# A decoder layer on eight cores: the first stage's loads taken in turn, its halves reordered, eight ada pairs fetched by two loads each

**Profiler page.** The page is one execution under the profiler, slowest core; times in us unless marked ns, Lnnn a source line. Parts: engine busy times, 40 slices in busy tenths (PEclk is TensorE's granted clock), DMA queues, the critical chain, the costliest instruction groups (busy, mean ns, idle before and its releaser), DMA issues.

```text
span 370.9 us, 4447 instructions; the slowest of 8 cores (367.1 to 370.9 us)
## 1 busy us (share of the span) xinstructions
PE 267.4 (72%) x1488; PEld 170.1 (46%) x1488; DVE 242.6 (65%) x568; ACT 147.0 (40%) x372; POOL 107.6 (29%) x111
## 2 busy tenths in 40 slices
PE   6787999999999998965549566097543555666554
PEld 2555666577677765855426222063221322223232
DVE  2679788689999879690996345963439744433453
ACT  1723223498668622212564324242322522222233
POOL 2000000074495000164255544155432163350000
PEclk9998999999969999995887699889955595556996
DMA  7999999999999999789999999999999999999980
GB/s 184 307 348 329 346 322 329 340 302 305 343 330 346 330 355 317 262 239 314 323 345 331 347 339 339 342 342 326 330 330 344 343 338 340 337 337 334 333 296 34
DMA packets 18330, 117.55 MB, mean 317 GB/s; under 512 B 2178, under 2 KB 2178, under 8 KB 6530
## 3 DMA queue, kind: packets, MB, share of 16 engines
q0 software_dynamic: 9648, 67.11, 53.6%
q1 hardware_dynamic: 8514, 50.08, 41.2%
q10 hardware_dynamic: 146, 0.07, 0.1%
HBM read 117.00 MB, written 0.26 MB: 316 GB/s over the span
## 4 chain that ended last, share of the span: by engine, by line
DMA 41%; PE 32%; DVE 14%; issue 6%; ACT 3%; SPq 1%; POOL 1%; POOLq 0%; another core or an unknown queue 0%; DVEq 0%; ACTq 0%
DMA ring<-in_experts,expert 15%; DMA ring<-in_experts,half_row 8%; DMA ring_more<-in_experts,expert 7%; DMA ada_early<-in_ada 6%; PE bank L1607 5%; PE bank L1241 4%; PE bank L1242 3%; PE bank L1243 3%; DMA wqo_raw<-in_w_qo 3%; DMA wa_raw<-in_w_a 3%; PE bank L1565 2%; DVE ada_raw L833 2%; PE bank L1310 1%; DVE dot_junk L1209 1%; PE bank L1456 1%
## 5 line engine op out<-in xcount | busy, mean ns | idle before, releaser
L1607 PE MATMUL bank<-ring,diag 128*64 128x256 f32 x352 | 63.1, 497 | 48.0 <-ACT diag L802 43.7
L1209 DVE CUSTOM_DVE_ANT_0 dot_junk<-ring,h_tok 128x1024 f32<-128x1024 f32 x44 | 53.1, 1224 | 50.7 <-DMA ring<-in_experts,expert 46.8
L554 POOL DMA_INDIRECT ring<-in_experts,expert x41 | 47.2, 1152 | 92.6 <-PE bank L1607 47.6
L1607 PEld LDWEIGHTS bank<-ring,diag 128*64 128x64 f32 x352 | 33.5, 176 | 80.5 <-issue 77.5
L1607 PE MATMUL bank<-ring_more,diag 128*64 128x256 f32 x160 | 28.7, 485 | 28.7 <-ACT diag L802 28.7
L798 ACT ACTIVATE gelu<-dots 128x1 f32<-128x1 f32 x64 | 12.8, 200 | 87.5 <-DVE dots L1209 87.4
L1209 DVE CUSTOM_DVE_ANT_0 dot_junk<-ring_more,h_tok 128x1024 f32<-128x1024 f32 x20 | 24.2, 1224 | 26.5 <-DMA ring_more<-in_experts,expert 26.2
L1607 PEld LDWEIGHTS bank<-ring_more,diag 128*64 128x64 f32 x160 | 14.8, 170 | 42.5 <-issue 41.1
L554 POOL DMA_INDIRECT ring_more<-in_experts,expert x20 | 22.6, 1128 | 39.3 <-PE bank L1607 31.6
L512 POOL TENSOR_TENSOR wv_lo<-wv_raw,wv_hi 128x512 fp32r<-128x512 f32 x5 | 7.3, 1465 | 75.7 <-DVE score L937 71.8
L802 ACT ACTIVATE diag<-half_sum,coef 128x64 f32<-128x64 f32 x64 | 22.3, 348 | 11.7 <-PE bank L1607 8.9
(11 more groups left out here) (300 smaller groups left out, 523.1 us busy)
## 6 DMA issues: line engine op xcount, KB each, us to landing
wa_raw<-in_w_a SPq DMA_DIRECT2D x8, 896.0 KB, 11.5
ada_raw<-in_ada SPq DMA_DIRECT2D x6, 1024.0 KB, 18.2
ada_early<-in_ada SPq DMA_DIRECT2D x6, 1024.0 KB, 17.9
wqo_raw<-in_w_qo SPq DMA_DIRECT2D x8, 512.0 KB, 10.4
wout<-in_wout SPq DMA_DIRECT2D x4, 1024.0 KB, 12.0
ada_side<-in_ada SPq DMA_DIRECT2D x4, 1024.0 KB, 15.0
wq<-in_wq SPq DMA_DIRECT2D x4, 1024.0 KB, 14.3
wg<-in_g SPq DMA_DIRECT2D x4, 1024.0 KB
```

Of the source, the lines that this page charges most:

```text
L554: pool.indirect_dma_start(out=ring_slot(n), out_offset=None, in_=experts, in_offset=bass.IndirectOffsetOnAxis(ap=expert[:, pair, k:k + 1], ...
L1209: V.tensor_tensor_reduce(out=dot_junk[:, n % 2, :], in0=ring_slot(n)[:, 0:D], in1=h2_tok[:, :], scale=1.0, scalar=0.0, op0=ALU.mult, op1=A ...
L1607: ins = mm(y_bank[k][below(half), 0:D // 4], diag[:, n % 2, :], v[:, c], start=(n == 0), stop=(n == SLOTS - 1))
```

**Timings so far.**

| what | before |
|---|---|
| time, median of 3 runs | 374.21 us |
| the profiled execution's own time | 373.03 us |
| its span, slowest core (the trace is of this one) | 370.9 us |
| TensorE busy | 267.4 us, 72% of the span |
| VectorE busy | 242.6 us, 65% |
| DMA | 117.55 MB, mean 317 GB/s |
| chain that ended last: DMA, TensorE, VectorE | 41%, 32%, 14% |

**Reference program.**

```python
ada = silu(c) @ w_ada + b_ada                 # c is one vector of 1024, w_ada is 1024 x 6144
sh1, sc1, g1, sh2, sc2, g2 = split(ada, 6)
h = rmsnorm(x, norm1_g) * (1 + sc1) + sh1     # x, h: 512 x 1024
z = h @ w_in + b_in                           # queries, keys, values and gates of both mixers
...                                           # mLSTM heads and top-k sparse attention on z, giving y
x = x + g1 * (y @ w_out)
h2 = rmsnorm(x, norm2_g) * (1 + sc2) + sh2
x = x + g2 * peer(h2)                         # 128 experts per token, gathered from a table
out = rmsnorm(x, final_g)
```

**Patch.**

- The list of loads takes ada pair k and weight block k in turn for k = 0 to 7. Before, ada pairs 3 and 4 were issued ahead of weight blocks 2 and 3, and pair 8 ahead of block 7. Behind it, the loads of `wqo_raw`, `wv_raw`, `wout` and the pairs 8 to 11 are partly in another order; `wout_load(0)` and `wout_load(1)` stand ahead of `wqo_load(3)` and `wqo_load(5)`.
- The load of weight block kb waits until its slot has been read by the low split and by the own matmuls of block kb - 3 (`wa_low`, `wa_own`), and no longer for all the matmuls of that block (`a_done`).
- Each of the first eight ada pairs is fetched by two loads of 512 KB, and its first chunk has a semaphore of its own.
- ScalarE makes `wa_hi` first, then `h_own`, then `hs_hi`. VectorE makes `scaled`, `wa_lo`, `hs_lo`, and only then the sums of the next ada pair, which stood between `scaled` and `hs_lo`. Two ada sums (16 and 17) move from the end of the stage into the indexer behind it.

```diff
@@ -335,7 +335,8 @@
         def ada_full(eng, n):
-            eng.wait_ge(S(f"ada_in{n // 2 % ADA_PAIRS}"), 16 * (n // 2 // ADA_PAIRS + 1))
+            name = "ada_first" if n < 2 * KB and n % 2 == 0 else "ada_in"
+            eng.wait_ge(S(f"{name}{n // 2 % ADA_PAIRS}"), 16 * (n // 2 // ADA_PAIRS + 1))
         @block.sync
         def _(sp):
@@ -346,6 +347,10 @@
                 if q >= ADA_PAIRS:
                     sp.wait_ge(S("ada_used"), 2 * (q - ADA_PAIRS) + 2)
+                if q < KB:
+                    sp.dma_start(ada_pair(q)[:, 0, :], ada_in[q][:, 0, :]).then_inc(S(f"ada_first{q % ADA_PAIRS}"), 16)
+                    sp.dma_start(ada_pair(q)[:, 1, :], ada_in[q][:, 1, :]).then_inc(S(f"ada_in{q % ADA_PAIRS}"), 16)
+                    return
                 sp.dma_start(ada_pair(q), ada_in[q]).then_inc(S(f"ada_in{q % ADA_PAIRS}"), 16)
             def block_load(m):
@@ -359,7 +364,8 @@
             def wa_load(kb):
                 if kb >= WA_SLOTS:
-                    sp.wait_ge(S("a_done"), kb - WA_SLOTS + 1)
+                    sp.wait_ge(S("wa_low"), kb - WA_SLOTS + 1)
+                    sp.wait_ge(S("wa_own"), kb - WA_SLOTS + 1)
                 sp.dma_start(wa_raw[:, kb % WA_SLOTS, :], w_a[kb]).then_inc(S(f"wa_in{kb % WA_SLOTS}"), 16)
             def wqo_load(kb):
@@ -383,40 +389,27 @@
                 sp.dma_start(wout[:, 2 * k:2 * k + 2, :], wout_in[:, 2 * k:2 * k + 2, :]).then_inc(S("wout_in"), 16)
-            ada_load(0)
-            wa_load(0)
-            ada_load(1)
-            wa_load(1)
-            ada_load(2)
-            ada_load(3)
-            wa_load(2)
-            ada_load(4)
-            ada_load(5)
-            wa_load(3)
-            ada_load(6)
-            wa_load(4)
-            ada_load(7)
-            wa_load(5)
-            wa_load(6)
+            for k in range(KB):
+                ada_load(k)
+                wa_load(k)
             ada_load(8)
-            wa_load(7)
+            wqo_load(0)
             wv_load(0)
-            wqo_load(0)
+            wqo_load(1)
+            wqo_load(2)
+            wv_load(1)
             ada_load(9)
-            wqo_load(1)
-            wv_load(1)
-            wqo_load(2)
             ada_load(10)
             ada_load(11)
+            wout_load(0)
             wqo_load(3)
             wqo_load(4)
-            wout_load(0)
             wv_load(2)
+            wout_load(1)
             wqo_load(5)
-            wout_load(1)
             wqo_load(6)
+            wout_load(2)
             wv_load(3)
-            wout_load(2)
             wqo_load(7)
             wout_load(3)
             block_pair_load(0)
@@ -606,11 +599,11 @@
                 A(wv_hi[:, kb % WV_SLOTS, :], wv_raw[:, kb % WV_RAW, :], ACT.Copy).then_inc(S("wv_high"), 1)
             for kb in range(KB):
+                wa_high(kb)
                 act.wait_ge(S("h_scaled"), kb + 1)
-                A(hs_hi[:, kb, :], scaled[:, kb % 2, :], ACT.Identity, bias=sh1[:, kb:kb + 1]).then_inc(S("h_high"), 1)
                 A(h_own[:, kb, :], scaled[:, kb % 2, WIN0:], ACT.Identity, bias=sh1[:, kb:kb + 1]
                   ).then_inc(S("h_own"), 1)
-                wa_high(kb)
+                A(hs_hi[:, kb, :], scaled[:, kb % 2, :], ACT.Identity, bias=sh1[:, kb:kb + 1]).then_inc(S("h_high"), 1)
                 if kb == 2:
                     act.wait_ge(S("xq_in2"), 16)
                     A(x_own[1][:, :, :], x[:, 4:8, OWN0:], ACT.Copy).then_inc(S("x_own"), 1)
@@ -883,19 +876,17 @@
                     dve.wait_ge(S("h_low"), kb - 1)
                 V.scalar_tensor_tensor(out=scaled[:, kb % 2, :], in0=x[:, kb, :], scalar=amp1[:, kb:kb + 1],
                                        in1=bank[7][:, :], op0=ALU.mult, op1=ALU.mult).then_inc(S("h_scaled"), 1)
-                if kb == 0:
-                    ada_sum(2)
-                elif kb + 1 < KB:
-                    shift_and_scale(kb + 1)
+                dve.wait_ge(S("wa_high"), kb + 1)
+                V.tensor_tensor(wa_lo[:, kb % 2, :], wa_raw[:, kb % WA_SLOTS, IA:], wa_hi[:, kb % 2, :].bitcast(fp32),
+                                ALU.subtract).then_inc(S("wa_low"), 1)
                 dve.wait_ge(S("h_high"), kb + 1)
                 V.scalar_tensor_tensor(out=hs_lo[:, kb, :], in0=scaled[:, kb % 2, :], scalar=sh1[:, kb:kb + 1],
                                        in1=hs_hi[:, kb, :].bitcast(fp32), op0=ALU.add, op1=ALU.subtract
                                        ).then_inc(S("h_low"), 1)
-                dve.wait_ge(S("wa_high"), kb + 1)
-                V.tensor_tensor(wa_lo[:, kb % 2, :], wa_raw[:, kb % WA_SLOTS, IA:], wa_hi[:, kb % 2, :].bitcast(fp32),
-                                ALU.subtract).then_inc(S("wa_low"), 1)
                 if kb == 0:
-                    shift_and_scale(1)
+                    ada_sum(2)
+                if kb + 1 < KB:
+                    shift_and_scale(kb + 1)
                 own.settle()
                 if kb == 4:
@@ -905,8 +896,6 @@
                                            ALU.mult))
-            ada_sum(16)
-            ada_sum(17)
             dve.wait_ge(S("a_out"), 1)
             V.tensor_copy(ik_up[64:128, :], ia[0:64, :]).then_inc(S("ik_up"), 1)
@@ -920,6 +909,7 @@
             dve.wait_ge(S("tok_tr"), 1)
             queries_ready(0)
             queries_ready(1)
+            ada_sum(16)
             dve.wait_ge(S("misc"), 1)
             for half in range(2):
@@ -937,6 +927,8 @@
                     ins = V.scalar_tensor_tensor(out=score[:, :], in0=relu[:, p % 2, :], scalar=w, in1=score[:, :],
                                                  op0=ALU.mult, op1=ALU.add)
                 ins.then_inc(S("idx_added"), 1)
+                if p == 1:
+                    ada_sum(17)
             ada_sum(18)
             dve.wait_ge(S("idx_sum"), 1)
@@ -1286,8 +1278,7 @@
                     ins = mm(bank[0][below(half), :], h_own[:, kb, WIN - OWN:],
                              wa_raw[:, kb % WA_SLOTS, QA + half * T:QA + (half + 1) * T], start=first, stop=last,
                              skip_group_check=True)
-                if last:
-                    ins.then_inc(S("qa_done"), 1)
+                ins.then_inc(S("qa_done" if last else "wa_own"), 1)
                 pe.wait_ge(S("h_low"), kb + 1)
                 pe.wait_ge(S("wa_low"), kb + 1)
                 if last:
```

**After the run.** The edit cost 0.76% of the run time.

The changed kernel takes 376.29 us (median of 13 runs) against 373.8 us for the kernel before (13 runs). The ratio is 1.0076, with a 95% interval of 1.0052 to 1.0099, so the change made the kernel slower by about 0.8%. 372.3 us was forecast. Some executions of any of these kernels run in a slower state, with a lower granted clock on some cores; the medians are of all runs and the ratios of the faster ones alone, so a ratio can differ a little from the quotient of two medians.

A forecast was written before the change was run, and what follows sets the result against it. The first stage was taken as bound by loads and, at two places, split order, with loads binding again behind it; 1.9 us (1.4 from fuller DMA, some 0.5 from the first stage) off 374.2 gives 372.3 us, range 369.4 to 374.8.

The forecast's parts named there:

- The first stage's gain: First stage: last weight block there at about 58 us, so TensorE leaves the stage some 5 to 6 us sooner.
- 3.1 us for ada pair 8: First stage: pair 8 no longer ahead of weight block 7 takes out 1.05 MB, about 3.1 us at 333 GB/s.
- younger loads share less: First stage: earlier issues keep younger loads from sharing, perhaps 2 us more gained.
- Most of that won't last: Behind the first stage TensorE waits for loads again; the last wqo block and the end come only 1.9 us sooner.
- The idle time of some 4 us: Behind the first stage, TensorE idles some 4 us at the last wqo block instead of 0.93 us.
- `wout_load(0)` issued earlier: In 72 to 92 us it should fill 1.4 us that the DMA engines lost before, at 311 GB/s against 334.
- The rival named in it: Idle at 80 to 100 us lowers the clock; `wout` ahead delays wqo blocks 3.1 us: 375.5 us; slower given 0.14.

**Why the prediction missed.**

**The step that failed: what the halved loads cost.** The forecast of 372.3 us took the DMA engines' rate in the first stage as given, 333 GB/s (read in 56 to 72 us; in 22 to 44 us it was 340), and counted only which bytes stand ahead of which. It gave the fetch of each ada pair (1 MB of `w_ada`) by two loads no price at all. These loads are the main cause of the slower kernel, 376.29 us against 373.8. Each of them read 4 KB out of every 8 KB in memory, and with that the DMA engines, busy all the time, moved 322 GB/s in 22 to 44 us where they had moved 340. With each pair fetched by one load again, and everything else as changed, the kernel took 371.69 us: 4.6 us for this one part. With two loads kept and the pairs stored so that each load reads one piece, it took 371.9 us.

The packets show it too. As the mean of the eight cores a 4 KB packet took 223 ns where every second 4 KB was skipped and 190 ns where the source was one piece, and an 8 KB packet 377 ns. An estimate from these: a pair costs 256 x 223 / 16 = 3.6 us in halves and 128 x 377 / 16 = 3.0 us whole, some 4.5 us over eight pairs. About 1.4 us of this come back, since the packets of the weight blocks between them took 325 ns instead of 346.

The bytes in order of time account for the last weight block of the first stage. Its last packet came at 59.1 us with whole loads, when the queue of these loads (q1) had moved 18.3 MB, and at 64.5 us in the changed kernel, when it had moved 19.3 MB (means of the cores). The changed kernel had moved 18.3 MB at 61.7 us, so 2.6 us are the lower rate; the other 2.7 us went into 1.0 MB of loads issued later that landed ahead of the block's last packet. With halves from one piece it was 59.2 us and 18.4 MB, so both parts go with the skipped 4 KB. Why later loads get ahead by it was not tested.

**How it reaches the end.** The kernel is bound by its loads in this stretch, and what they lose is hardly made up: from the changed kernel to the one with whole loads the end of the first stage moves by 5.2 us (67.4 to 62.2), the first gather of experts by 4.4 us (159.2 to 154.8), the time by 4.6 us.

**The first stage's gain: one term right, the other too large.** The last weight block was forecast at about 58 us and the stage's end 5 to 6 us sooner: 3.1 us for ada pair 8, no longer ahead of that block, and perhaps 2 us because younger loads share less. With whole loads the block came at 59.5 us, and the own queries were written 4.7 us sooner than before (62.2 against 66.9). The block's last packet came 3.9 us sooner. By then 19.4 MB had been moved before and 18.3 MB with whole loads; the difference is about the pair's 1.05 MB, and took 3.3 us. Nothing is left in these bytes for less sharing, and the other 0.6 us are a slightly higher rate. In the changed kernel the block came at 64.8 us, later than the 63.3 us of before, though issued some 7 us sooner.

**"Most of that won't last": right in size, by luck on the way.** It was forecast that 1.9 us of the stage's gain would reach the end, since the loads behind the stage bind again, and with whole loads the time fell by 2.0 us, from 373.71 to 371.69 us. But the way was another. The last `wqo_raw` block, the weights of the own queries and gates, was to be used 1.9 us sooner; TensorE reached it at 103.0 us with whole loads, 0.8 us later than the 102.2 of before (means of the cores). The idle time of some 4 us, forecast at this last block, stood at block 3. And `wout_load(0)` issued earlier was to fill the DMA engines in 72 to 92 us: with whole loads they moved 324 GB/s there in the new order, but 329 in the old one, against 311 before, so the new order was not needed for it, and the kernel took 371.72 us in the old one. The tile that ScalarE writes behind all these blocks, `mo_tok`, came 1.4 us sooner with whole loads and the first gather 0.8 us, in one profiled execution of each kernel; where the other part of the 2.0 us lies was not settled.

**The rival named in it: near the number, by the wrong cause.** A wait moved to 80 to 100 us, a lower clock behind it and `wout` ahead of wqo blocks were to give 375.5 us. They are there: TensorE waits 4.02 us for wqo block 3 until 90.7 us, the clock is granted at 0.79 in 92 to 106 us on that core, and TensorE reaches the last wqo block at 107.7 us, 5.4 us later than before. But with the old order of these loads put back, and the halved loads kept, the kernel still took 376.47 us. And the kernel with whole loads has a wait of 4.22 us there and a clock of 0.74 in 80 to 92 us, and is faster than before. The new order moves the middle of the kernel, `mo_tok` at 109.6 against 106.7 us with the old one, and nothing that could be measured at the end. The clock's share wasn't measured alone. In the kernel before, `wout` 0 moved ahead alone gave a ratio of 1.0034, with an interval from 1.0000 to 1.0068. In its trace five of the cores run at a clock of 0.50 in 118 to 124 us and start the first gather some 4 us later behind `mo_tok` than the other three; whether the moved load brings that on stays open.

**The range.** The stated range, 369.4 to 374.8 us, held no case in which a load itself becomes slower; 376.29 us lies outside.

**What to carry to other kernels.**

Where the DMA engines are full, splitting a load in order to start work on its first part sooner is a change of the access pattern first: look at what each part reads in memory, and lay the data out so that each part is one piece. A lower rate than before in the same stretch, at a DMA share of 1.00 in both, is the sign of it (here 322 against 340 GB/s), and no wait of an engine shows it as such. A large wait that newly appears in the middle, even with a lower clock behind it, is a suspect and not yet the cause: here one of 4.22 us stood in a kernel that was faster than before. So put the suspects back one by one.

**What the runs showed of the hardware.**

- Where the ada loads read 4 KB out of every 8 KB, the DMA engines moved less than with the same loads from one piece: in 32 to 44 us, mean of the cores, 312 against 336 GB/s at a DMA share of 1.0 in both. In 22 to 56 us of core 0 the rate in slices of 0.85 us swung from 167 to 436 GB/s, against 276 to 412. Why the swings come was not tested. The Trainium skill, "DMA: Bandwidth & Descriptors", section "Latency and other measured facts", tells of a like effect at far larger row pitches that are powers of two (from 512 KiB up), with layout in one piece as a cure, and marks its mechanism as an inference. The cure held here, from 376.29 to 371.9 us; no run here shows those pitches.
- Packets of 4 KB were no slower for their bytes than packets of 8 KB where the source was contiguous: twice 190 ns against 377 ns, means of the eight cores.
- Loads of 512 KB into 64 partitions, the two halves one after the other in the queue, brought the rate from 336 down to 230 GB/s (32 to 44 us, mean of the cores, against the contiguous halves) and the kernel to 398.88 us against 371.9. The Trainium skill, "SBUF — State Buffer", sections "Door 1: The DMA port swizzle (why `[64,N]` ≈ `[32,N]`)" and "Can I just issue two DMAs to hit both halves?", has partitions 0 to 63 on half of the ports and states that two such loads do not add up. The trace agrees: 230 GB/s for a mix of such loads and loads into 128 partitions.
